# Moving GpSimd's share of projections and preparations to VectorE, and reordering loads at stage starts

**Profile.** One profiled execution on the slowest core, in us unless ns is written; L12 is line 12 of the kernel. 1 busy time (PEld: TensorE's weight loads), 2 busy tenths in 40 slices (PEclk: granted clock), 3 DMA queues, 4 the chain that ended last, 5 costly groups with the idle time before them and its releaser, 6 DMA issues. The chain is left out here.

```text
span 8813.8 us, 83153 instructions
## 1 busy us (share of the span) xinstructions
PE 6911.6 (78%) x30058; PEld 4513.9 (51%) x30058; DVE 5228.3 (59%) x8462; ACT 1683.1 (19%) x3369; POOL 3526.7 (40%) x2894
## 2 busy tenths in 40 slices
PE   7989868788774777777779897687988747777776
PEld 5875658788342222222258666587873522222222
DVE  5533756653557677777565237565535477777774
ACT  1012234211111111111110222332111111111111
POOL 2310411200225777777634014021002257777775
PEclk8989989887887999999989898898878879999999
DMA  4334531121428999999933345311223299999998
GB/s 154 118 118 142 191 130 61 42 61 42 178 81 309 409 410 406 408 405 398 385 122 120 120 138 207 120 39 52 58 80 140 78 346 409 410 407 407 402 403 355
DMA packets 736190, 1952.34 MB, mean 222 GB/s; under 512 B 136137, under 2 KB 260874, under 8 KB 731788
## 3 DMA queue, kind: packets, MB, share of 16 engines
q0 software_dynamic: 368640, 1342.34, 38.4%
q1 hardware_dynamic: 367154, 604.87, 19.5%
HBM read 1807.28 MB, written 145.99 MB: 222 GB/s over the span
## 5 line engine op out<-in xcount | busy, mean ns | idle before, releaser
L722 PE MATMUL expert_acc<-expert_row,expert_diag 128*128 128x512 f32 x4992 | 2441.5, 620 | 887.5 <-DMA expert_row<-in_peer_v,expert_idx 570.2
L722 PEld LDWEIGHTS expert_acc<-expert_row,expert_diag 128*128 128x128 f32 x4992 | 880.7, 193 | 2425.5 <-issue 1349.0
L841 DVE CUSTOM_DVE_ANT_0 expert_junk<-expert_row,expert_h 128x1024 f32<-128x1024 f32 x1280 | 1554.2, 1221 | 904.9 <-DMA expert_row<-in_peer_u,expert_idx 848.8
L685 POOL DMA_INDIRECT expert_row<-in_peer_u,expert_idx x1280 | 1215.4, 950 | 571.0 <-issue 328.6
L685 POOL DMA_INDIRECT expert_row<-in_peer_v,expert_idx x1280 | 1221.3, 954 | 502.3 <-issue 285.3
L407 POOL TENSOR_TENSOR proj_wl<-proj_w,proj_wh 128x2048 fp32r<-128x2048 f32 (+1 forms) x80 | 444.7, 5559 | 995.3 <-DVE proj_wh L451 995.3
L754 ACT ACTIVATE expert_diag<-expert_ident,expert_wt 128x128 f32<-128x128 f32 x1248 | 464.9, 397 | 1637.2 <-PE expert_acc L722 1504.8
L382 PE MATMUL proj_ps<-proj_wl,proj_hT 128*128 128x512 f32 (+1 forms) x1600 | 634.1, 396 | 54.9 <-issue 49.0
L382 PE MATMUL proj_ps<-proj_wh,proj_hT 128*128 128x512 f32 (+1 forms) x1600 | 631.0, 394 | 0.0
L382 PE MATMUL proj_ps<-proj_wh,proj_hTl 128*128 128x512 f32 (+1 forms) x1600 | 630.1, 394 | 0.0
L2095 POOL TENSOR_TENSOR scan_kl<-scan_hkT,scan_ex 128x1024 f32<-128x1024 f32 x70 | 177.8, 2540 | 935.2 <-ACT scan_ex L2060 935.2
(11 more groups left out here) (466 smaller groups left out, 10673.4 us busy)
## 6 DMA issues: line engine op xcount, KB each, us to landing
proj_w<-in_w_in SPq DMA_DIRECT2D x30, 2048.0 KB, 9.8
na_modw<-in_w_mod_late SPq DMA_DIRECT2D x48, 1024.0 KB, 5.3
mcols_w<-in_w_in SPq DMA_DIRECT2D x32, 1024.0 KB, 6.5
scratch_PR<-proj_o SPq DMA_DIRECT2D x30, 1024.0 KB, 5.3
rprep_xs<-scratch_PR SPq DMA_DIRECT2D x30, 928.0 KB, 13.1
gprep_xs<-scratch_PR SPq DMA_DIRECT2D x30, 768.0 KB, 10.6
scratch_RQ<-rprep_res SPq DMA_DIRECT2D x10, 2304.0 KB, 7.2
rw_x<-scratch_RQ SPq DMA_DIRECT2D x40, 512.0 KB, 6.0
```

Of the source, the lines that this page charges most:

```text
L685: pool.indirect_dma_start(out=slot(kind, n), out_offset=None, in_=e.peer_u if kind == "dot" else e.peer_v, in_offset=bass.IndirectOffsetOn ...
L722: mm = pe.matmul(acc[:, i % 2, c, :], diag[:, done % DIAGS, :], slot("sum", n)[:, c * CHUNK:(c + 1) * CHUNK], start=(k == 0), stop=(k == P ...
L841: dve.tensor_tensor_reduce(junk[:, n % 2], slot("dot", n), flat(h[:]), 1.0, 0.0, ALU.mult, ALU.add, hid[:, k:k + 1]).then_inc(s.dot, 1)
```

**Starting point.**

| what | value |
|---|---|
| median of 3 runs | 8819.17 us (8818.88 to 8831.84) |
| profiled execution | 8815.94 us |
| its span | 8813.8 us |
| TensorE matmul busy | 6911.6 us (78%) |
| VectorE busy | 5228.3 us (59%) |
| GpSimd busy | 3526.7 us (40%) |
| mean granted TensorE clock | 0.913 |

**Reference program.**

```python
def centred_dwconv(x, w):                  # the taps, CONV_K = 3
    L = x.shape[1]
    xp = jnp.pad(x, ((0, 0), (pad, pad), (0, 0)))
    return sum(xp[:, j:j + L] * w[j] for j in range(CONV_K))
...
P = split_in(h @ lp['w_in'])               # the projection, 1024 x 12112
...
qkv = jax.nn.silu(centred_dwconv(P['gdn_qkv'], lp['gdn_conv']))
q = l2_normalize(to_heads(q, GD_H))
k = l2_normalize(to_heads(k, GD_H))
if latent:
    q, k = axial_rope(q), axial_rope(k)    # the rotation
...
prev, nxt = centred_shift(xr)
xr = (xr + lp['rw_mu'][0] * (prev - xr) + lp['rw_mu'][1] * (nxt - xr)).astype(f32)
...
gates = jax.nn.sigmoid(P['merge'].astype(f32)).reshape(B, L, N_BRANCH, D_MODEL)
branches = jnp.stack([y_a, y_b, y_c, y_d], axis=2)
proj = jnp.einsum('blmc,mcd->blmd', branches, lp['w_branch'])
out = jnp.sum(gates * proj, axis=2).astype(dt) @ lp['w_out']
```

**Modification.** The subtraction that makes a chunk's low weights goes from GpSimd to VectorE, directly behind the operation that makes the high part. VectorE splits the first tile of hidden rows ahead of the first weights and the other four behind them; TensorE transposes two tiles ahead of the multiplication instead of one. In the first preparation VectorE makes all taps and all of the rotation, with the tap weights on a semaphore of their own; in the second it makes the whole shift, and the second tile is loaded behind the small weights. Both scan stages wait for their constants in parts, each just before its first use. In merge, a tile's attention row is loaded ahead of the next tile's scan rows, gates come ahead of both, and TensorE turns and multiplies the attention branch of every tile before it waits for the others.

```diff
@@ -362,6 +362,7 @@
                         t.then_inc(s_t, 1)
 
                 turn(0)
+                turn(1)
 
                 def multiply(g, first, last):
                     for b in range(2):
@@ -370,8 +371,6 @@
                         pe.wait_ge(s_low, 4 * g + (2 * b + 2))
                         for m in range(TILES):
                             if first and not b:
-                                if m + 1 < TILES:
-                                    turn(m + 1)
                                 pe.wait_ge(s_h, 2 * (m + 1))
                             if not first or b:
                                 mine = len(ev[m % 2])
@@ -383,6 +382,8 @@
                                                    theirs[:, b, k, 0:width], start=(k == 0 and n_product == 0),
                                                    stop=(k == KD - 1 and n_product == 2))
                             mm.then_inc(s_mm, 1)
+                            if first and not b and m + 2 < TILES:
+                                turn(m + 2)
 
                 in_pairs(pe, multiply)
 
@@ -394,21 +395,6 @@
                     eng.wait_ge(s_mm, 2 * TILES * g + (TILES * b + m + 1))
                     copy(o[:, b, m, 0:width], ps[:, m, 0:width]).then_inc(s, 1)
 
-            @block.gpsimd
-            def _(pool):
-                def split_low(g, first, last):
-                    for b in range(2):
-                        cols = slice(0, size(last, b))
-                        if not first:
-                            pool.wait_ge(s_mm, 2 * TILES * g + TILES * (b - 1))
-                        for half in range(2):
-                            blocks = slice(half * KD // 2, (half + 1) * KD // 2)
-                            pool.wait_ge(s_high, 4 * g + (2 * b + half + 1))
-                            pool.tensor_tensor(w_low[:, b, blocks, cols], w[:, b, blocks, cols],
-                                               w_high[:, b, blocks, cols], ALU.subtract).then_inc(s_low, 1)
-
-                in_pairs(pool, split_low)
-
             @block.vector
             def _(dve):
                 step = Chain(dve, s_dve)
@@ -425,8 +411,8 @@
                 dve.wait_ge(s_mc, 1)
                 four_blocks = lambda ap: ap.rearrange("p (q t) -> p q t", q=4)
 
-                def hidden():
-                    for i in range(2 * TILES):
+                def hidden(tiles):
+                    for i in range(2 * tiles[0], 2 * tiles[-1] + 2):
                         m, half = i // 2, i % 2
                         dve.wait_ge(s_mod, i + 1)
                         here = slice(4 * half, 4 * half + 4), slice(m * P, (m + 1) * P)
@@ -436,6 +422,8 @@
                         dve.wait_ge(s_h, i + 1)
 
                 def split_high(g, first, last):
+                    if first:
+                        hidden([0])
                     for b in range(2):
                         dve.wait_ge(s_w[b], 16 * g + 16)
                         if not first:
@@ -451,8 +439,11 @@
                             dve.scalar_tensor_tensor(out=w_high[:, b, blocks, cols], in0=w[:, b, blocks, cols],
                                                      scalar=4097.0, in1=dist[:, :, cols], op0=ALU.mult,
                                                      op1=ALU.subtract).then_inc(s_high, 1)
+                            dve.wait_ge(s_high, 4 * g + (2 * b + half + 1))
+                            dve.tensor_tensor(w_low[:, b, blocks, cols], w[:, b, blocks, cols],
+                                              w_high[:, b, blocks, cols], ALU.subtract).then_inc(s_low, 1)
                         if first and not b:
-                            hidden()
+                            hidden(range(1, TILES))
                         if b:
                             read_out(dve, dve.tensor_copy, 1, s_v, g, 0, size(last, 0), first)
                         elif not first:
@@ -948,29 +939,34 @@
                 for b, v in enumerate((e.rw_gn_w[l], e.rw_gn_b[l])):
                     sp.dma_start(gn[:, b, :], v.partition_broadcast(P)).then_inc(n_w, 16)
 
-                def load_tile(m):
+                def load_attention(m):
                     if m >= 2:
                         sp.wait_ge(s_a, m - 1)
                     sp.dma_start(by_branch[:, m % 2, 1, :], e.Y[m * P:(m + 1) * P, :]).then_inc(s_y[m % 2], 16)
+
+                def load_gates(m):
                     if m >= 1:
                         sp.wait_ge(s_mix, m)
                     r = ROW_CTX if m == 0 else ROW_LAT + (m - 1) * P
                     sp.dma_start(gates[:], e.PR[r:r + P, COL['merge']:COL['merge'] + N_BRANCH * D]).then_inc(s_g, 16)
 
-                load_tile(0)
+                load_attention(0)
+                load_gates(0)
                 for b in ORDER:
                     sp.dma_start(wb[:, b * CB:(b + 1) * CB, :],
                                  e.w_branch[l, b].rearrange("(c p) d -> p c d", p=P)).then_inc(s_w[b], 16)
                 load_norm(1)
+                load_attention(1)
                 sp.dma_start(wo[:], e.w_out[l].rearrange("(k p) d -> p k d", p=P)).then_inc(s_wo, 16)
                 sp.dma_start(gamma[:], e.ln1_g[l].partition_broadcast(P)).then_inc(s_wo, 16)
                 sp.dma_start(beta[:], e.ln1_b[l].partition_broadcast(P)).then_inc(s_wo, 16)
                 for kind, m in turns:
                     if kind == "A":
                         if m:
+                            load_gates(m)
                             if m + 1 < TILES:
+                                load_attention(m + 1)
                                 load_norm(m + 1)
-                            load_tile(m)
                         continue
                     if m:
                         sp.wait_ge(s_new, m)
@@ -1019,7 +1015,7 @@
                     pe.wait_ge(s_y[m % 2], 16 * (m // 2 + 1))
                     turned = 0
                     for at, b in enumerate(ORDER):
-                        while turned < (N_BRANCH if m or at else 1):
+                        while turned < (N_BRANCH if at else 1):
                             if turned == 1:
                                 pe.wait_ge(n_gdn, m + 1)
                                 pe.wait_ge(n_rwkv, m + 1)
...
@@ -1530,9 +1526,9 @@
                             .then_inc(s_load[m % 3], 16)
 
                 load(0)
+                sp.dma_start(cw[:].rearrange("p j w -> p (j w)"),
+                             e.gdn_conv[l].rearrange("j w -> (j w)").partition_broadcast(P)).then_inc(s.cw, 16)
                 ld = Loads(sp, s.weights)
-                ld(cw[:].rearrange("p j w -> p (j w)"),
-                   e.gdn_conv[l].rearrange("j w -> (j w)").partition_broadcast(P))
                 ab_cols = slice(COL['gdn_a'], COL['gdn_a'] + 16)
                 ld(ab[:, 0, :], e.PR[ROW_CTX:ROW_CTX + P, ab_cols])
                 ld(ab[:, 1:TILES, :], by_tile(e.PR[ROW_LAT:ROW_LAT + LAT, ab_cols]))
@@ -1566,33 +1562,9 @@
                 for f in range(GDN_FILL):
                     mc.multiply(pe, NA_FILL + f, other)
 
-            @block.gpsimd
-            def _(pool):
-                step = Chain(pool, s.pool)
-                pool.wait_ge(s.weights, 96)
-
-                def taps(m):
-                    xs = xs3[:, m % 3]
-                    pool.wait_ge(s_load[m % 3], 48 * (m // 3 + 1))
-                    step(pool.tensor_tensor(xs[:, 1, :], xs[:, 1, :], cw[:, 1, :], ALU.mult))
-                    step(pool.tensor_tensor(xs[:, 2, :], xs[:, 2, :], cw[:, 2, :], ALU.mult))
-                    pool.tensor_tensor(xs[:, 1, :], xs[:, 1, :], xs[:, 2, :], ALU.add).then_inc(s.taps, 1)
-
-                taps(0)
-                for m in range(TILES):
-                    if m + 1 < TILES:
-                        taps(m + 1)
-                    pool.wait_ge(s.rot, m + 1)
-                    if m:
-                        pool.wait_ge(s.done, m)
-                    x1, x2 = halves(m)[:, :, 0, :], halves(m)[:, :, 1, :]
-                    step(pool.tensor_tensor(ax(rot[:, :, 1, :]), ax(x1), table(m, 1), ALU.mult))
-                    step(pool.tensor_tensor(ax(tmp[:, 1]), ax(x2), table(m, 0), ALU.mult))
-                    pool.tensor_tensor(rot[:, :, 1, :], rot[:, :, 1, :], tmp[:, 1], ALU.add).then_inc(s.turned, 1)
-
             @block.scalar
             def _(act):
-                act.wait_ge(s.weights, 96)
+                act.wait_ge(s.weights, 80)
                 act.activation(rate[:], rate[:], ACT.Exp).then_inc(s.e, 1)
                 act.wait_ge(s.t, 1)
                 act.activation(sm[:, 2], sm[:, 2], ACT.Exp).then_inc(s.e, 1)
@@ -1617,9 +1589,18 @@
             @block.vector
             def _(dve):
                 step = Chain(dve, s.dve)
-                dve.wait_ge(s.weights, 96)
-
                 all_tiles = lambda ap: ap.unsqueeze(1).to_broadcast([P, TILES, 8])
+
+                def taps(m):
+                    xs = xs3[:, m % 3]
+                    dve.wait_ge(s_load[m % 3], 48 * (m // 3 + 1))
```

(87 more changed lines are left out.)

**Estimate beforehand.** Expert stages, most of the span, stay; TensorE paces steady projections, and gains come at stage starts, preparations and merge. Terms 52 - 18 + 10 + 40 + 24 + 12 = 120 us gained give 8700 us, between 8645 and 8765 us.

**Outcome.** Faster: a run takes 1.9% less time than it did.

The changed kernel takes 8666.01 us (median of 4 runs, 8654.84 to 8673.19) against 8824.24 us for the kernel before in the runs beside it: a ratio of 0.9813 (95% interval 0.9801 to 0.9825), or 158 us. The span of the profiled execution falls from 8813.8 to 8669.7 us, by 144 us; the profiled execution lay 8 us under the median for the kernel before and 6 us over it for the changed one.

| stage | before, us | after, us | difference |
|---|---|---|---|
| input projections | 993.1 | 971.8 | -21.3 |
| projections ahead of the experts | 534.0 | 513.7 | -20.3 |
| first preparation | 313.0 | 307.6 | -5.4 |
| second preparation | 369.5 | 344.5 | -25.0 |
| scan | 1061.6 | 1026.8 | -34.8 |

The account below looks back on a forecast made before the run.

Parts of the forecast that it names:

- Scans: Scan stages: VectorE starts first scan 20 us earlier with z and first constants alone, 40 us gained; RWKV scan about 12.
- Merge: Merge: second attention tile waited 21.7 us behind other loads; half should come back, 24 us gained in all.
- Projections: Four input and expert projections: second chunk 13 us earlier in each, 4 x 13 = 52 us gained.
- the start: Projections' start: VectorE operations of estimated 2.2 us replace GpSimd's subtractions, first weights ready some 5 to 8 us earlier.
- the second chunk: Projections: TensorE's second chunk, which waited 12.2 us for low halves, expected 13 us earlier.
- transposing two tiles ahead frees VectorE for chunk two about 6 us sooner: Projections: turning rows two tiles ahead lets VectorE reach the second chunk's weights about 6 us sooner.
- First preparation: First preparation: VectorE's added work lengthens tiles not held by ScalarE; 9 us lost per layer, 18 us in all.
- VectorE takes over taps and rotation, about 8.5 us a tile at undisturbed speed: First preparation: moved work costs VectorE about 8.5 us a tile, at 1.76 instead of 4.87 us an operation.
- the tiles that were not held by ScalarE lengthen: First preparation: tiles where VectorE did not wait for ScalarE get longer; 9 us lost per layer put on the stage.
- Second preparation: Second preparation: first tile gains about 14 us, later tiles pay two operations of 2.08 us; net 5, 10 in all.

**Why the prediction was right, and which of its terms were off.**

The forecast of 8700 us (8645 to 8765 us) held the time, 8666.01 us, on its faster side. Its sum, 120 us, was 147 us in the stages concerned, less 2.5 us in stages that the change does not touch. That the sum came this near is in part luck: the two preparations were 38 us better than forecast, the projections and the first scan together 16 us worse.

**The main cause.** Most of the gain is the order of loads and waits: with all reorderings but GpSimd's work left where it was, the kernel took 8719.22 us against 8819.49 us, 100 us gained. The largest part of that are the scans that begin while their later constants are still arriving. With the new order of loads and the old waits for everything, the kernel took 8728.15 us and the two scan stages together their old time, 2019.5 us; waiting in parts took 48 us off them. The second cause is VectorE no longer held up by GpSimd: moving the work alone, in the old order, took 8768.68 us against 8819.49 us, 51 us gained. GpSimd set busy again beside VectorE, on a tile that nobody reads, cost the changed kernel 124 us (8790.04 us).

**Scans: the mechanism right, the size of each in part luck.** The forecast was that work starts before the last constant is there, worth 40 us in the first scan and 12 us in the RWKV scan; 34.8 and 13.1 us were measured. VectorE's first operation of the first scan comes 5.5 us after the load of its forget bound is issued instead of 24.3 us, 18.9 us earlier in the first layer, where 20 us had been forecast. In the RWKV scan TensorE's first multiplication comes 6.3 us after the stage's first load instead of 19.5 us, and 13 us earlier in the second layer too. That is 26 us in both layers, twice the forecast, but the stage gained 2.8 us in the first layer and 10.3 us in the second, so the 12 us were met by luck. Over the traces on record the two scans together took 2019.4 to 2021.7 us with the old waits (three kernels) and 1957.6 to 1978.9 us with the new ones (five kernels). So their gain in sum stands clear, and its split between the two does not.

**Merge: right.** 24 us were forecast from the 21.7 us wait for the second attention row, half of it per layer (which is 21.7 us and not 24 us); 26.8 us were measured. With TensorE turning all rows first, as it used to, merge still gained 19.4 us, so the order of the loads is the larger part; the other 7.4 us come from multiplying the attention branch first. The rest of the removed wait is now a wait for the gates: VectorE's first multiplication of the second tile came 82.0 us after merge's first weight load before and 71.3 us after.

**Projections: the start right in sum, the second chunk wrong.** The first weights were forecast 5 to 8 us sooner, because VectorE makes both parts of them. The first multiplication came 6.7 us sooner, but the weights only 3.3 us (their last low part ended at 71.06 instead of 74.33 us). With the work moved alone they were ready at 68.49 us, 5.8 us sooner; splitting the first tile of rows ahead of them takes part of that back. The other 3.4 us come from the transposition of the second tile, which used to stand between the weights and the first multiplication. The step that failed is "transposing two tiles ahead frees VectorE for chunk two about 6 us sooner". With the reordering alone the second chunk started at 121.75 us instead of 123.08 us, and the projections gained 3.3 us in all. The diff tells why: the old loop turned tile m+1 at the head of round m, behind the multiplication of tile m-1, and the new one turns tile m+2 at the end of round m, which is the same place in TensorE's order. Only the second tile is turned earlier. What brought the second chunk 10.9 us forward is that its weights are split in 13.8 us (98.26 to 112.05 us on VectorE) instead of 18.1 us (104.96 to 123.0 us on both engines), on top of the 6.7 us of the earlier start. Four projections gained 41.6 us where 52 us had been forecast.

**First preparation: the wrong sign.** 18 us lost were forecast, 5.4 us gained were measured. The step that failed is "VectorE takes over taps and rotation, about 8.5 us a tile at undisturbed speed" together with "the tiles that were not held by ScalarE lengthen". The moved work is 7.3 us a tile, by which VectorE's waits for ScalarE grew in a kernel without it. What the sum left out is that VectorE's other operations in the stage had been stretched by GpSimd too: an operation on 8 columns took 1.21 us beside GpSimd and takes 0.17 us alone, one of 512 elements 1.64 us instead of 0.69 us. VectorE's busy time in the stage fell from 109.3 to 95.1 us although it makes 101 operations instead of 71. The tile that had not been held, 14.1 us before, did lengthen, to 19.3 us; but the one ahead of it shrank from 26.2 to 20.7 us. That is the pace of TensorE's merge columns, six of which ScalarE copies out between two sigmoids, one every 3.45 us. The four intervals between the tiles add up to 90.1 us before and 89.9 us after. The 2.7 us gained per layer therefore lie ahead of the first tile, in a VectorE operation on 40 columns. ScalarE's merge copies wait for what it leads to. The operation in the kernel before, then in the changed one:

```profile
862.17 3.28 DVE L1624 TENSOR_SCALAR gprep_sm<-gprep_sm 128x40 f32<-128x40 f32 x1
...
852.13 0.18 DVE L1605 TENSOR_SCALAR gprep_sm<-gprep_sm 128x40 f32<-128x40 f32 x1
```

With the moved work left out altogether the first four tiles started just as far apart (29.1, 20.7 and 20.7 us), and the stage was only 6.9 us a layer shorter: the work filled waits.

**Second preparation: right mechanism, less than half the size.** 10 us gained were forecast and 25.0 us measured. The forecast was 14 us a layer from the first tile, less two more operations of 2.08 us in each later one, 5 us net; taken at its word, with four later tiles, that is a loss of 2.6 us. The second tile starts 15.0 us after the first instead of 33.7 us, 18.7 us sooner. The third tile gives 8.6 us of that back: its predecessor pays the two operations, and VectorE waits 10.2 instead of 5.8 us for ScalarE. At the last tile 12.3 us are left. The later tiles had also been held up by GpSimd when their rows arrived: three operations on 512 elements there took 3.66, 4.47 and 2.81 us before and 0.69 us each after.

**The hold itself.** In the trace of before, GpSimd and VectorE in the first preparation:

```profile
905.79 3.76 POOL L1578 TENSOR_TENSOR gprep_xs<-gprep_xs,gprep_cw 128x1536 f32<-128x1536 f32 x1
...
906.30 4.87 DVE L1631 TENSOR_TENSOR gprep_xs<-gprep_xs,gprep_cw 128x1536 f32<-128x1536 f32 x1
```

GpSimd ran from 905.79 to 909.55 us, and VectorE's operation, begun at 906.30 us, ended at 911.17 us, 1.62 us behind it, which is nearly its own undisturbed length of 1.76 us. All twelve operations of this size that VectorE began beside GpSimd in the two layers ended 1.6 us behind the GpSimd operation. The 26 on 512 elements that took longer than their 0.69 us ended 0.55 us behind it, whether they had taken 1.6 or 4.5 us. A held operation does not run at a reduced rate; it waits. The Trainium skill, in "SBUF — State Buffer" under "SBUF: two separate sides", calls the port pair that the two engines share "an **exclusive lock**, not a bandwidth split" which whoever starts first holds for the whole instruction, against VectorE operations with two SBUF inputs among others, where the GpSimd operation reads SBUF. The trace agrees with its 1.62 us, and the unneeded GpSimd operations that cost 124 us agree with it too, since neither engine touched a tile that the other one wrote.

**What to carry to other kernels.**

Wait for each constant where it is first used, and load in the order of first use: at the head of a short stage such waits are on the path, and here 48 us came from a few semaphores. An engine whose operations hold up the busy one is not free help: in the projections two VectorE operations of 2.29 us replaced a VectorE operation of 6.47 us and a GpSimd operation of 4.9 us. When durations are read for an estimate, take them from rows where the other engine is idle, and before work is counted as lost in a stage, look whether the engine that takes it waits there for another one anyway, and follow that wait to its end: here VectorE waited for ScalarE, and ScalarE for TensorE.

**What the hardware showed that was not expected.**

Work on GpSimd that nothing waits for made a stage of 154 us 39 us longer in each layer. Short operations are not spared: with GpSimd busy one on 8 columns (TENSOR_SCALAR) took 1.22 us, against 0.17 us without. Not every one is held, though: a RECIPROCAL on 8 columns, begun while a GpSimd operation had 3 us to go, took its usual 0.20 us. The two scan stages also vary by some 10 us in a layer from kernel to kernel where their code is the same: the RWKV scan took 478.1 us in the second layer of the kernel before and 488.0 us with the engines alone moved. The mean granted TensorE clock in these two stretches was 0.81 and 0.78 of full speed; what sets it was not tried.
